# A decoder step on one core: stationary router weights, norms by chunk, light experts turned by transposes, one piece of program for a large expert's rows

## The chip, the cores and the metric

The kernel runs on one core of a Trainium2 chip. The metric is device time in microseconds (us) of one execution. Before the change the median of three runs is 1817.08 us (1814.07 to 1820.89). The engines are named as in the profile: PE (TensorE), PEld (its weight loads), DVE (VectorE), ACT (ScalarE), POOL (GpSimd), SP (SyncE, here the queue that issues the loads).

## What is computed

One step of a decoder for two groups that share all weights: 256 prompt tokens and 8 x 4 sample tokens, 288 in all, width 1024, float32. There are two layers. Each sub-layer has the same frame:

```python
def rms_norm(x, g):
    y = x * lax.rsqrt(jnp.mean(x * x, axis=-1, keepdims=True) + RMS_EPS)
    return y * g
def modulate(x, g, shift, scale):
    return rms_norm(x, g) * (1 + scale) + shift
# x += gate * f(modulate(x, ...)); shift, scale and gate come from a matmul with the conditioning vector
```

Layer 0 has attention and a recurrent mixer, then a dense SwiGLU of 2816. Layer 1 has a pooling mixer (trailing windows of 2, 4, 8 and 16 tokens, minus the token, and a linear map), then eight experts of which each token uses two:

```python
logits = h @ router_w + router_b
top_v, top_i = lax.top_k(logits, 2)
gates = softmax(top_v)
y = sum_e combine[:, e] * (silu(h @ wg[e]) * (h @ wu[e])) @ wd[e]      # 1024 x 3584 each
```

## The kernel before

Activations lie with features on the partitions: `xT`, `hT`, `yT`, `tmpT` are eight chunks of 128 features by 288 tokens (256 of the prompt, then 32 samples). The order on each engine is written out by hand, one stream of program per engine, and semaphores join them. PSUM has eight banks, handed out in turn by `Banks.open`.

**Norms.** Norm `i` is 0 (mixer), 1 (dense layer), 2 (pooling), 3 (experts). ACT squares the chunks into `tmpT` (`square_all`), PE sums them over the partitions with a matrix of ones (`mean_square`), DVE brings in the epsilon (`mean_of`, L2216), ACT takes the inverse root as exp(-0.5 ln v) (L1859, L1860) with a table load for each, and DVE multiplies all of `xT` by it into `hT` in one instruction (L2220). `modulated` then multiplies (L2228) and shifts (L2229) the samples and does the prompt chunk by chunk with one instruction each (L2232), which gives `h_ready`. PE's next matmuls wait for `h_ready`.

**Late modulation.** The matmuls of the conditioning (`ada(1, 6)` to `ada(1, 11)`) stand in PE's stream behind `mean_square(2)`. ACT copies their results (L1838), PE's `fold` waits for that copy (`ada_copied`), and the pooling matmuls come behind the folds. In ACT's stream these copies, and two of the pooling buffer (L2128), stand behind `root(2)`.

**Routing.** With norm 3 done, PE computes the logits with `hT` as weights and `routerw` (8 columns) as the moving operand: 3 blocks of tokens x 8 chunks. Then come 24 transposes of `hT` to rows (`htok`, L1806). DVE adds the bias (L2663), finds the two best, and gives `picked`; PE counts ranks by triangular matmuls (`rank_mm`), DVE numbers the tokens (L989 on), writes one-hot tables (`moe_hot`) and plans the order of the experts (`moe_plan`). PE gathers the tokens by matmuls with the tables, in two parts (`moe_gather`), the second after the plan and the second tables.

**Experts.** An expert with over 64 tokens is heavy and passes with a width of 144 or 176 (`MID`, `CAP`; `by_kind` chooses one of two bodies); one with at most 64 is light. Each has four rounds over a quarter of its 3584 hidden units. The plan pairs each heavy expert with a light one: `heavy_round`, then `light_round`, four times; the others run alone. Weights of a round fill six places in SBUF, each reloaded by SP as soon as it is used (`moe_round`, L921). In `light_round` the tokens are the weights of the array and gate and up lie in two halves of a bank; `turn` brings the product back to features on partitions, 4 pieces for part 0 and 3 for part 1, by matmuls with an identity; `turn(0)` stands between the chunks of `hidden(1)`, `turn(1)` behind `down(0)`. At the end of a heavy expert `heavy_rows` transposes its sums to rows (16 transposes, L734).

PE's plain matmuls are issued through a helper `mm` and so all show as L1128. A float32 matmul is two MATMUL records (two passes), a transpose is one.

Of the kernel before, what the change touches and what calls it, by code (L numbers as in the profile page):

```python
# [14 lines left out]
P = 128  # L15
# [173 lines left out]
class Named:  # L189
# [5 lines left out]
    def __call__(self, name):  # L195
        if name not in self.made:
# [8 lines left out]
               "mix_ready exts_zero ext_done picked top_ready placed planned numbered weighted y2 y0 y1"),  # L205
    "scalar": ("siluc c_copied lf_exp lf_ln wl_tanh gl_sigmoid kk_squared kk_rooted qk_squared qk_rooted "
               "so_copied fst_copied gn_squared gn_rooted gate_spread top_exped scaled2 scaled0 scaled1"),
    "tensor": ("c_turned vec_turned vec2_turned lf_turned last_turned um_mm so_mm fst_mm route_mm rank_mm"),
    "gpsimd": ("vrow_zero silucT_zero last_zero lf_spread hats s0t_scaled tables_zero pad_zero"),
# [75 lines left out]
def build_program(nc, a, y_p, y_s, k_p, k_s, v_p, v_s, lf_p, lf_s, st_p, st_s, sh_p, sh_s, pool_p, pool_s):  # L285

    ctx = ExitStack()
    with ctx:
# [34 lines left out]
        routerw = sb("routerw", [P, DC, NE])  # L323
# [139 lines left out]
        small = sb("small", [P, 64])  # L463

# [171 lines left out]
        def light_round(pe, mm, R):  # L636
# [15 lines left out]
            def turn(part):  # L652
                pe.wait_ge(*after("moe_act", 5 * R + 2 * part + 2))
                for j in range(PARTS[part][1]):
                    m = mm(B[TURN + part][:, HALF * j:HALF * (j + 1)], ea[0:HALF, part, P * j:P * (j + 1)],
                           ident[0:HALF, 0:HALF], True, True)
                m.then_inc(s("moe_turn"), 1)
# [272 lines left out]
        def moe_tensor(pe, mm):  # L930
# [6 lines left out]
            with pe.Fori(0, ITEMS) as i:  # L937
                held, many, light, both, x, heavy = slot_of_plan(pe, i)

                with pe.If(held + light > 0):  # L940
# [10 lines left out]
                    with pe.If(held > 0):  # L951
                        by_kind(pe, many, lambda k: heavy_rows(pe, k, heavy, ROUNDS * x + ROUNDS + ROUNDS * both))
# [173 lines left out]
        def _(pe):  # L1126
# [668 lines left out]
            b = banks.open(pe, "route", (s("logits"), 3))  # L1795
            for blk, (t0, w) in enumerate(BLK):
                for c in range(DC):
                    if blk == 0:
                        pe.wait_ge(s("h_ready"), 3 * DC + c + 1)
                    last = mm(b[0:w, NE * blk:NE * (blk + 1)], hT[:, c, t0:t0 + w], routerw[:, c, :], c == 0, c == DC - 1)  # L1800
            last.then_inc(once.give("route_mm"), 1)
            for n in range(6):
# [4 lines left out]
                last.then_inc(s("ht_mm"), 1)  # L1807

# [10 lines left out]
            last.then_inc(once.give("rank_mm"), 1)  # L1819
            pe.wait_ge(*once("gate_spread"))  # L1820
# [12 lines left out]
        def _(act):  # L1833
# [28 lines left out]
            def root(i):  # L1862
                act.wait_ge(s("ms_read"), i + 1)
                inverse_root(rstd[:, :], s("rooted"))

# [248 lines left out]
            root(1)  # L2114
            for n in range(FF // P):
# [8 lines left out]
            root(2)  # L2124
            for half in range(2):
# [13 lines left out]
            root(3)  # L2139

# [34 lines left out]
        def _(dve):  # L2175
# [38 lines left out]
            def mean_of(i):  # L2214
                dve.wait_ge(s("ms_ready"), i + 1)
                do(TS(rstd[:, :], banks[f"ms{i}"][:, 0:N], 1.0 / D, RMS_EPS, ALU.mult, ALU.add), s("ms_read"))  # L2216
                if i == 3:
                    mods_late()
                dve.wait_ge(s("rooted"), i + 1)
                do(TT(hT[:, :, :], xT[:, :, :], spread(rstd[:, :], 1, DC), ALU.mult))  # L2220
# [691 lines left out]
```

## Time and profile before

| | us |
|---|---|
| median of three runs | 1817.08 (1814.07 to 1820.89) |
| the profiled execution | 1820.28 |
| its span in the trace | 1818.4 |
| PE busy | 1672.1 (92%) |
| DVE, ACT, POOL busy | 357.4, 229.9, 91.4 |
| mean DMA rate | 264 GB/s |

The span can be cut into three: up to about 718 us the mixer, the dense layer and the pooling; from there to about 776 us the last norm and the routing; then the experts to 1791 us and the writing of the result. The rows below are from the profiled execution; times in them count from the start of its span. The granted clock (PEclk) is a share of full speed: 1.00 is 2.4 GHz and 0.50 is 1.2 GHz.

### The profile page before, as it was taken

The page shows a single profiled execution, that of the slowest core. Times are in us where ns is not written, and L with a number is a line of the kernel's source. Part 1 is how long each engine was busy: PE and PEld are TensorE (multiplying, and loading weights), DVE is VectorE, ACT ScalarE, POOL GpSimd, SP SyncE. Part 2 cuts the span into 40 slices and gives each one's busy share as a digit, 9 for nine tenths or more (in the row PEclk, how much of TensorE's full clock was granted, in tenths as well). Part 3 has the DMA queues.
Part 4 walks back from the last instruction along what each step waited for, and adds up shares of the span by engine and source line. Part 5 has one row for each costly group of instructions (what it writes and reads, how often), then busy time and mean ns, then how long its engine had stood idle before and what let it go on. Part 6 is the DMA issues. An engine that isn't in the chain of part 4 may idle for free.

```text
span 1818.4 us, 28152 instructions
## 1 busy us (share of the span) xinstructions
PE 1672.1 (92%) x11184; PEld 1229.0 (68%) x11185; DVE 357.4 (20%) x752; ACT 229.9 (13%) x458; POOL 91.4 (5%) x142
## 2 busy tenths in 40 slices
PE   5999899889999998887999999999999999999873
PEld 3677676667777765632769788688779778876321
DVE  2225753520111137600000000100000000001002
ACT  2114333210000012200100000100000100000001
POOL 5000420100000004000000000000000000000001
PEclk8999899799999998898999999999999999999987
DMA  9762234742653467079968879899999989999994
GB/s 337 260 239 93 86 94 98 244 153 93 231 185 139 162 231 255 2 274 387 393 241 328 325 266 336 317 316 386 349 340 368 345 317 342 384 349 339 394 387 178
DMA packets 234962, 480.19 MB, mean 264 GB/s; under 512 B 16319, under 2 KB 90435, under 8 KB 234755
## 3 DMA queue, kind: packets, MB, share of 16 engines
q1 hardware_dynamic: 229259, 470.47, 72.0%
q0 software_dynamic: 4080, 5.44, 1.0%
q10 hardware_dynamic: 1552, 3.28, 0.5%
q8 instruction: 52, 0.85, 0.2%
q14 instruction: 19, 0.16, 0.0%
HBM read 472.13 MB, written 7.38 MB: 264 GB/s over the span
## 4 chain that ended last, share of the span: by engine, by line
PE 80%; DMA 6%; DVE 5%; SPq 4%; issue 2%; ACT 1%; ACTq 0%; DVEq 0%
PE bank L1128 79%; DMA ring<-in_moe_w_up 5%; SPq L2821 1%; SPq L2828 1%; SPq L2803 1%; SPq L2813 1%; DMA ring<-in_w_in 1%; DVE wide L2220 0%; DVE wide L2645 0%; DMA ring<-in_state_rwkv 0%; PE bank L734 0%; PE bank L1322 0%; DVE wide L2236 0%; DVE ring L2503 0%; ACT other L767 0%
## 5 line engine op out<-in xcount | busy, mean ns | idle before, releaser
L1128 PE MATMUL bank<-wide,ring 128*128 128x144 f32 (+4 forms) x4560 | 688.1, 318 | 16.8 <-issue 7.1
L1128 PEld LDWEIGHTS bank<-wide,ring 128*128 128x128 f32 (+2 forms) x4560 | 609.4, 184 | 100.5 <-issue 31.5
L1128 PE MATMUL bank<-ring 128*64 128x512 f32 (+4 forms) x1824 | 296.3, 480 | 40.1 <-DMA ring<-in_moe_w_up 26.8
L1128 PE MATMUL bank<-other,ring 128*128 128x144 f32 (+3 forms) x1760 | 269.4, 321 | 0.0
L1128 PEld LDWEIGHTS bank<-other,ring 128*128 128x128 f32 (+1 forms) x1760 | 245.6, 187 | 23.2 <-issue 4.2
L1128 PEld LDWEIGHTS bank<-ring 128*64 128x64 f32 (+2 forms) x1824 | 120.5, 150 | 196.5 <-issue 187.7
L1128 PE MATMUL bank<-ring,other 128*64 128x512 f32 x560 | 128.0, 596 | 8.4 <-ACT other L767 8.4
L840 DVE TENSOR_TENSOR other<-other,bank 64x512 f32<-64x512 f32 (+1 forms) x40 | 24.5, 612 | 441.9 <-ACT other L764 441.9
L1128 PEld LDWEIGHTS bank<-ring,other 128*64 128x64 f32 x560 | 38.4, 137 | 75.4 <-issue 64.3
L858 DVE TENSOR_TENSOR other<-other,bank 128x288 f32<-128x288 f32 (+3 forms) x48 | 20.9, 436 | 339.2 <-PE bank L1128 313.1
L1128 PEld LDWEIGHTS bank<-const,other 64*128 64x128 f32 (+3 forms) x624 | 54.9, 166 | 36.6 <-issue 30.3
L764 ACT ACTIVATE other<-bank 64x512 f32<-64x512 f32 (+1 forms) x40 | 21.6, 540 | 394.5 <-PE bank L1128 382.6
L1128 PE MATMUL bank<-const,other 64*128 64x64 f32 (+4 forms) x624 | 62.4, 264 | 0.9 <-DVE other L840 0.6
L777 ACT ACTIVATE other<-bank 128x288 f32<-128x288 f32 (+3 forms) x48 | 18.9, 396 | 350.1 <-PE bank L1128 331.5
L1838 ACT ACTIVATE other<-bank 128x512 f32<-128x512 f32 (+6 forms) x71 | 35.5, 527 | 154.1 <-PE bank L1128 128.3
L1128 PE MATMUL bank<-ring,silucT 128*32 128x512 f32 x384 | 48.9, 637 | 5.7 <-DMA ring<-in_ada_w 5.7
L2782 POOL TENSOR_TENSOR small<-const 128x1 f32<-128x1 f32 x1 | 0.2, 192 | 1061.5 <-DMA expert_rows<-ring 1061.5
L2598 DVE TENSOR_TENSOR other<-other,bank 128x288 f32<-128x288 f32 x22 | 10.0, 454 | 163.5 <-PE bank L1128 163.5
L2119 ACT ACTIVATE other<-bank 128x288 f32<-128x288 f32 x22 | 9.0, 410 | 214.6 <-PE bank L1128 214.6
L767 ACT ACTIVATE other<-bank 128x256 f32<-128x256 f32 (+1 forms) x40 | 14.3, 357 | 157.1 <-PE bank L1128 157.1
L1128 PE MATMUL bank<-other 128*128 128x288 f32 (+3 forms) x128 | 31.9, 426 | 2.2 <-DVE wide L1095 1.1
L1128 PE MATMUL bank<-wide,const 128*128 128x288 f32 (+1 forms) x82 | 26.3, 461 | 6.4 <-DVE wide L2236 2.4
(364 smaller groups left out, 848.2 us busy)
## 6 DMA issues: line engine op xcount, KB each, us to landing
ring<-in_moe_w_gate SPq DMA_DIRECT2D x32, 2048.0 KB, 8.4
ring<-in_moe_w_up SPq DMA_DIRECT2D x32, 2048.0 KB, 12.8
ring<-in_moe_w_down SPq DMA_DIRECT2D x32, 2048.0 KB, 16.7
ring<-in_ada_w SPq DMA_DIRECT2D x24, 2048.0 KB, 10.5
ring<-in_moe_w_gate SPq DMA_DIRECT2D x32, 1536.0 KB, 11.1
ring<-in_moe_w_up SPq DMA_DIRECT2D x32, 1536.0 KB, 14.8
ring<-in_moe_w_down SPq DMA_DIRECT2D x32, 1536.0 KB, 16.5
ring<-in_w_in SPq DMA_DIRECT2D x5, 2048.0 KB, 9.1
```

The costliest lines, as they stand in the source:

```text
L764: act.activation(sg[0:HALF, part, 0:P * n], B[part][HALF:P, 0:P * n], ACT.Silu).then_inc(s("moe_silu"), 2)
L767: act.activation(eaT_few[:, j0:j0 + n, :], B[TURN + part][:, 0:n * HALF].rearrange("p (j q) -> p j q", j=n), ACT.Copy).then_inc(s("moe_sil ...
L777: act.activation(sg[:, p % 2, 0:w], B[2 * (p % 2)][:, 0:w], ACT.Silu).then_inc(s("moe_silu"), 3 if p == 3 else 1)
L840: dve.tensor_tensor(ea[0:HALF, part, 0:P * n], sg[0:HALF, part, 0:P * n], B[part][0:HALF, 0:P * n], ALU.mult)\
L858: dve.tensor_tensor(eaT[:, 2 * p:2 * p + n, 0:k], sg[:, p % 2, 0:n * k].rearrange("p (c q) -> p c q", c=n), B[2 * (p % 2) + 1][:, 0:n * k] ...
L1128: return pe.matmul(out, lhsT, rhs, start=start, stop=stop, skip_group_check=True)
L1838: me.give(act.activation(out, in_, ACT.Copy), sem)
L2598: do(TT(ffact[:, i % 2, n % 4, :], ffsilu[:, n % 2, :], banks[f"up{n}"][:, 0:N], ALU.mult), s("act_ready"))
L2803: sp.dma_start(dst, src).then_inc(s(f"slot{place_of(g)}"), 16)
L2813: sp.dma_start(dst, src).then_inc(s("small_loaded"), 16)
L2821: return sp.value_load(pages[0:1, NPG * q + j:NPG * q + j + 1], min_val=0, max_val=a["cache_fox_k"].shape[1] - 1)
L2828: sp.dma_start(dst, src).then_inc(s(sem), 16)
```

## The change

Norms 1 to 3 no longer scale all of `xT` at once. DVE multiplies the samples by their gain before the root is there, then by the root, then shifts them; each prompt chunk is one scalar-tensor-tensor step from `xT` (times gain, times root; `h_scaled`), and ACT adds the shift (`shifted`) and gives `h_ready`. The router's weights become the stationary operand, padded with zeros to 32 columns, on the four column groups of the array; DVE copies the partial sums to SBUF, and three matmuls with the constant `fold` add the groups and turn the logits to tokens by experts. Of the row transposes 4 stand between, 12 behind the logits, 8 behind the ranks. In `turn` all but the first piece are `pe.transpose`. `heavy_rows` is one body, always of width `CAP`; the copies and stores of the rows keep their two widths.

```diff
@@ names that are given once: part_copied (vector), logit_mm (tensor), routerw_zero (gpsimd) are added
-        routerw = sb("routerw", [P, DC, NE])
+        routerw = sb("routerw", [P, DC, 32])
+        router_part = tmpT[:, 0, :]
@@ light_round, turn
                 for j in range(PARTS[part][1]):
-                    m = mm(B[TURN + part][:, HALF * j:HALF * (j + 1)], ea[0:HALF, part, P * j:P * (j + 1)],
-                           ident[0:HALF, 0:HALF], True, True)
+                    out, in_ = B[TURN + part][:, HALF * j:HALF * (j + 1)], ea[0:HALF, part, P * j:P * (j + 1)]
+                    if j == 0:
+                        m = mm(out, in_, ident[0:HALF, 0:HALF], True, True)
+                    else:
+                        m = pe.transpose(out, in_, ident[0:HALF, 0:HALF])
@@ moe_tensor
-                        by_kind(pe, many, lambda k: heavy_rows(pe, k, heavy, ROUNDS * x + ROUNDS + ROUNDS * both))
+                        heavy_rows(pe, CAP, heavy, ROUNDS * x + ROUNDS + ROUNDS * both)
@@ tensor, routing
-            b = banks.open(pe, "route", (s("logits"), 3))
-            for blk, (t0, w) in enumerate(BLK):
-                for c in range(DC):
-                    if blk == 0:
-                        pe.wait_ge(s("h_ready"), 3 * DC + c + 1)
-                    last = mm(b[0:w, NE * blk:NE * (blk + 1)], hT[:, c, t0:t0 + w], routerw[:, c, :], c == 0, c == DC - 1)
+            b = banks.open(pe, "route", once("part_copied"))
+            for c in range(DC):
+                pe.wait_ge(s("h_ready"), 3 * DC + c + 1)
+                last = mm(b[32 * (c % 4):32 * (c % 4) + 32, 0:N], routerw[:, c, :], hT[:, c, :], c < 4, c >= 4)
             last.then_inc(once.give("route_mm"), 1)
-            for n in range(6):
+
+            def rows_of_h(n):
...
+            rows_of_h(0)
+            pe.wait_ge(*once("part_copied"))
+            b = banks.open(pe, "logit", (s("logits"), 3))
+            for blk, (t0, w) in enumerate(BLK):
+                last = mm(b[0:w, NE * blk:NE * (blk + 1)], router_part[:, t0:t0 + w], K("fold")[:, 0:NE], True, True)
+            last.then_inc(once.give("logit_mm"), 1)
+            for n in range(1, 4):
+                rows_of_h(n)
@@ tensor, behind the ranks
             last.then_inc(once.give("rank_mm"), 1)
+            rows_of_h(4)
+            rows_of_h(5)
@@ scalar; shifted(i) is called right behind root(i) for i = 1, 2, 3
+            def shifted(i):
+                shift = modT[i // 2][:, 24 * (i % 2):24 * (i % 2) + 8, :]
+                for c in range(DC):
+                    act.wait_ge(s("h_scaled"), DC * (i - 1) + c + 1)
+                    v = hT[:, c, 0:NP]
+                    me.give(act.activation(v, v, ACT.Identity, bias=shift[:, c, 0:1]), s("h_ready"))
@@ vector, mean_of
+                if i:
+                    hs = by_seq(hT[:, :, NP:N])
+                    do(TT(hs, by_seq(xT[:, :, NP:N]), spread(gainT[i][:, :, 1:9], 3, NT), ALU.mult))
                 dve.wait_ge(s("rooted"), i + 1)
-                do(TT(hT[:, :, :], xT[:, :, :], spread(rstd[:, :], 1, DC), ALU.mult))
+                if i == 0:
+                    do(TT(hT[:, :, :], xT[:, :, :], spread(rstd[:, :], 1, DC), ALU.mult))
@@ vector, modulated
-                do(TT(hs, hs, spread(gainT[i][:, :, 1:9], 3, NT), ALU.mult))
+                if i:
+                    do(TT(hT[:, :, NP:N], hT[:, :, NP:N], spread(rstd[:, NP:N], 1, DC), ALU.mult))
+                else:
+                    do(TT(hs, hs, spread(gainT[i][:, :, 1:9], 3, NT), ALU.mult))
                 do(TT(hs, hs, spread(mod(i, 0)[:, :, 1:9], 3, NT), ALU.add))
                 for c in range(DC):
                     v = hT[:, c, 0:NP]
+                    if i:
+                        me.give(STT(v, xT[:, c, 0:NP], gainT[i][:, c, 0:1], rstd[:, 0:NP], ALU.mult, ALU.mult), s("h_scaled"))
+                        continue
@@ vector, routing
             dve.wait_ge(*once("route_mm"))
+            do(dve.tensor_copy(router_part, banks["route"][:, 0:N]), once.give("part_copied"))
+            dve.wait_ge(*once("logit_mm"))
@@ gpsimd, at the start; sync waits for it ahead of the small loads
+            me.step(pool.memset(routerw[:, :, :], 0.0), once.give("routerw_zero"))
```

ACT's stream around the norm of the pooling, of the kernel before (L1855 squares, L1859 and L1860 the root, L2128 the pooling buffer, L1838 the copies of the late modulation):

```order
L1855 ACTIVATE wide<-wide 128x288 x8
L1859 ACT_TABLE_LOAD
L1859 ACTIVATE rstd<-rstd 128x288
L1860 ACT_TABLE_LOAD
L1860 ACTIVATE rstd<-rstd 128x288
L2128 ACTIVATE other<-bank 128x32x15 x2
L1838 ACTIVATE other<-bank 128x512 x4
L1838 ACTIVATE other<-bank 48x512 x2
```

The same place of the change (L1869 squares, L1873 and L1874 the root, L1886 the new shifts):

```order
L1869 ACTIVATE wide<-wide 128x288 x8
L1873 ACT_TABLE_LOAD
L1873 ACTIVATE rstd<-rstd 128x288
L1874 ACT_TABLE_LOAD
L1874 ACTIVATE rstd<-rstd 128x288
L1886 ACTIVATE wide<-wide,modT 128x256 x8
L2152 ACTIVATE other<-bank 128x32x15 x2
L1852 ACTIVATE other<-bank 128x512 x4
L1852 ACTIVATE other<-bank 48x512 x2
```

Eight activations stand between the root and the copies; no table load was added.

PE's stream from the router to the first gather, before (L1806 and L1827 are the transposes of `hT` and `xT`, the rows with `low` the ranks, those with `silucT` the gates of the samples):

```order
L1128 MATMUL bank<-routerw,wide 128x8 x16
L1128 MATMUL bank<-routerw,wide 32x8 x8
L1806 MATMUL bank<-const,wide 128x128 x16
L1806 MATMUL bank<-const,wide 32x128 x8
L1128 MATMUL bank<-low,const 128x8 x3
L1128 MATMUL bank<-low,const 32x8 x3
L1128 MATMUL bank<-low,const 128x8 x3
L1128 MATMUL bank<-const,silucT 32x128 x8
L1827 MATMUL bank<-const,wide 128x128 x16
L1827 MATMUL bank<-const,wide 32x128 x8
L1128 MATMUL bank<-other 128x288 x48
```

And in the change (L1809 and L1841 are the transposes):

```order
L1132 MATMUL bank<-wide,routerw 32x288 x8
L1809 MATMUL bank<-const,wide 128x128 x4
L1132 MATMUL bank<-const,wide 128x8 x2
L1132 MATMUL bank<-const,wide 32x8
L1809 MATMUL bank<-const,wide 128x128 x12
L1132 MATMUL bank<-low,const 128x8 x3
L1132 MATMUL bank<-low,const 32x8 x3
L1132 MATMUL bank<-low,const 128x8 x3
L1809 MATMUL bank<-const,wide 32x128 x8
L1132 MATMUL bank<-const,silucT 32x128 x8
L1841 MATMUL bank<-const,wide 128x128 x16
L1841 MATMUL bank<-const,wide 32x128 x8
```

24 router matmuls became 8 and 3, and the ranks stand behind 16 transposes in place of 24.

## Rows read from the trace of the kernel before

**Rows 1.** The page, chain that ended last, by engine.
```profile
PE 80%; DMA 6%; DVE 5%; SPq 4%; issue 2%; ACT 1%; ACTq 0%; DVEq 0%
```
**Rows 2.** Windows: length, PE, PEld, DVE, ACT, POOL (records), PEclk, DMA share, GB/s.
```profile
1235.68:1297.85 62.17, 61.75 (x442) 49.25 (x442) 3.58 (x7) 3.31 (x8) 0.00 (x0) 1.00 0.97 357
1715.00:1743.00 28.00, 21.92 (x109) 9.11 (x107) 1.91 (x3) 1.79 (x4) 0.00 (x0) 0.94 1.04 390
```
**Rows 3.** Timeline of PE in a pair's light round (start, us, engine, line, operation).
```profile
1290.65 1.10 PE L1128 MATMUL bank<-const,other 64*128 64x64 f32 x8
1291.68 1.51 PE L1128 MATMUL bank<-ring 128*64 128x384 f32 x8
...
1296.55 0.88 PE L1128 MATMUL bank<-const,other 64*128 64x64 f32 x6
1297.85 2.37 PE L1128 MATMUL bank<-ring,other 128*64 128x512 f32 x10 [0.42 <-ACT other L767]
```
**Rows 4.** Groups by form: PE's turns (count, then busy us, mean ns).
```profile
L1128 PE MATMUL bank<-const,other 64*128 64x64 f32 x280 | 39.6, 279 | 0.6 <-DVE other L840 0.6
```
**Rows 5.** Timeline: PE's transposes of `hT` and of `xT` in the routing.
```profile
727.67 4.73 PE L1806 MATMUL bank<-const,wide 128*128 128x128 f32 x24
...
736.00 2.84 PE L1827 MATMUL bank<-const,wide 128*128 128x128 f32 x24
```
**Rows 6.** Timeline of the dense layer's norm.
```profile
391.86 2.56 DVE L2220 TENSOR_TENSOR wide<-wide,rstd 128x2304 f32<-128x2304 f32 x1 [2.33 <-ACT rstd L1860]
...
395.38 2.67 DVE L2232 TENSOR_SCALAR wide<-wide,gainT,modT 128x256 f32<-128x256 f32 x8
...
395.94 6.37 PE L1128 MATMUL bank<-wide,ring 128*128 128x288 f32 x16 [6.97 <-DVE wide L2232]
```
**Rows 7.** Groups by form: DVE steps over a chunk of 256.
```profile
L2232 DVE TENSOR_SCALAR wide<-wide,gainT,modT 128x256 f32<-128x256 f32 x32 | 10.7, 407 | 0.1
...
L2236 DVE SCALAR_TENSOR_TENSOR wide<-wide,modT 128x256 f32<-128x256 f32 x8 | 3.9, 485 | 0.3
```
**Rows 8.** Timeline: an ACT activation over 128x256 of the last norm.
```profile
715.55 0.40 ACT L2147 ACTIVATE silucT<-modT 128x256 f32<-128x256 f32 x1
```
**Rows 9.** Timeline from the norm of the pooling to its residual.
```profile
681.20 1.01 ACT L2128 ACTIVATE other<-bank 128x480 f32<-128x480 f32 x2
...
687.62 1.23 DVE L2638 COPY other<-wide 128x2048 f32<-128x2048 f32 x1
...
696.42 2.19 PE L1128 MATMUL bank<-wide,other 128*128 128x288 f32 x8
...
703.84 0.48 DVE L2236 SCALAR_TENSOR_TENSOR wide<-bank,modT,wide 128x256 f32<-128x256 f32 x1
```
**Rows 10.** Windows: one of six alike (684 to 696) between folds and pooling.
```profile
688.00:690.00 2.00, 2.00 (x20) 1.73 (x17) 1.97 (x2) 0.60 (x1) 1.91 (x2) 1.00 0.23 76
```
**Rows 11.** Timeline of the routing.
```profile
719.82 7.92 PE L1128 MATMUL bank<-routerw,wide 128*128 128x8 f32 x48 [3.88 <-DVE wide L2232]
...
730.22 0.18 DVE L2672 TENSOR_TENSOR low<-low 128x24 f32<-128x24 f32 x1
...
732.24 1.96 PE L1128 MATMUL bank<-low,const 128*128 128x8 f32 x18
...
734.31 0.17 DVE L989 COPY low<-bank 128x8 f32<-128x8 f32 x1 [3.71 <-PE bank L1128]
```
**Rows 12.** The page's groups: PE's matmuls of 32 columns on column groups.
```profile
L1128 PE MATMUL bank<-ring,silucT 128*32 128x512 f32 x384 | 48.9, 637 | 5.7 <-DMA ring<-in_ada_w 5.7
```
**Rows 13.** Timeline of PE in the two gathers.
```profile
739.84 13.35 PE L1128 MATMUL bank<-other 128*128 128x288 f32 x50 [1.00 <-issue]
754.34 13.85 PE L1128 MATMUL bank<-other 128*128 128x288 f32 x46 [1.15 <-DVE wide L1095]
```
**Rows 14.** Windows: two microseconds of the routing.
```profile
730.00:732.00 2.00, 2.00 (x13) 1.77 (x12) 0.53 (x3) 1.47 (x3) 0.00 (x0) 0.60 0.03 8
```
**Rows 15.** The chain, ahead of the first pair's first light round.
```profile
930.31 3.48 issue
```

More of the change, by code:

```diff
@@ L204 @@
                "packed k_ready q_ready vs_ready pb_ready pk_ready um_read sas_ready ys_ready gn_centred "
-               "mix_ready exts_zero ext_done picked top_ready placed planned numbered weighted y2 y0 y1"),
+               "mix_ready exts_zero ext_done part_copied picked top_ready placed planned numbered weighted y2 y0 y1"),
     "scalar": ("siluc c_copied lf_exp lf_ln wl_tanh gl_sigmoid kk_squared kk_rooted qk_squared qk_rooted "
                "so_copied fst_copied gn_squared gn_rooted gate_spread top_exped scaled2 scaled0 scaled1"),
-    "tensor": ("c_turned vec_turned vec2_turned lf_turned last_turned um_mm so_mm fst_mm route_mm rank_mm"),
-    "gpsimd": ("vrow_zero silucT_zero last_zero lf_spread hats s0t_scaled tables_zero pad_zero"),
+    "tensor": ("c_turned vec_turned vec2_turned lf_turned last_turned um_mm so_mm fst_mm route_mm logit_mm rank_mm"),
+    "gpsimd": ("vrow_zero silucT_zero routerw_zero last_zero lf_spread hats s0t_scaled tables_zero pad_zero"),
 }
@@ L2114, in _ @@
             root(1)
+            shifted(1)
             for n in range(FF // P):
@@ L2124, in _ @@
             root(2)
+            shifted(2)
             for half in range(2):
@@ L2139, in _ @@
             root(3)
+            shifted(3)
             def gate_rows(n):
@@ L2661, in _ @@
             dve.wait_ge(*once("route_mm"))
+            do(dve.tensor_copy(router_part, banks["route"][:, 0:N]), once.give("part_copied"))
+            dve.wait_ge(*once("logit_mm"))
             for blk, (_, w) in enumerate(BLK):
-                me.give(TT(logit[0:w, blk, :], banks["route"][0:w, NE * blk:NE * (blk + 1)], routerb[0:w, :], ALU.add), s("logits"))
+                me.give(TT(logit[0:w, blk, :], banks["logit"][0:w, NE * blk:NE * (blk + 1)], routerb[0:w, :], ALU.add), s("logits"))
             dve.wait_ge(s("logits"), 3)
@@ L2808, in _ @@
                            (fbias[:, :], a["fox_f_bias"].rearrange("o h -> h o")),
-                           (routerw[:, :, :], a["moe_router_w"][0].rearrange("(c p) e -> p c e", p=P)),
+                           (routerw[:, :, 0:NE], a["moe_router_w"][0].rearrange("(c p) e -> p c e", p=P)),
                            (routerb[:, :], a["moe_router_b"].to_broadcast([P, NE])),
                            (pages[:, :], a["page_table"].rearrange("b j -> (b j)").unsqueeze(0))]
+            sp.wait_ge(*once("routerw_zero"))
             for dst, src in small_loads:
```

## The prediction

> **What bounds the kernel now.** I read the chain of waits first. It lies 80% on TensorE (PE) and 6% on DMA [rows 1], so the question for every part of the change is whether it shortens TensorE's own queue or a stretch in which TensorE stands and waits. Then the stretches of the expert stage. A round in which a heavy and a light expert run as a pair takes 62.17 us and has 61.75 us of matmul; its DMA share is 0.97, while a stretch of 28 us, about a round, of a light expert alone shows 1.04 with 21.9 us of matmul [rows 2]. So pair rounds end on TensorE, with a few us of DMA to spare (62.17 us at 357 GB/s are 22.2 MB; at the 390 GB/s of the lone rounds they would take 57 us), and lone rounds end on DMA. The eight experts have four rounds each, 32; 20 of these are light (below), so 12 are heavy ones, each with a light one beside it: 12 pair rounds and 8 lone ones. Last, the three norms and the routing: there one engine works at a time, and a saving passes straight to the end as long as what comes next is not held by something else.
>
> **Turns of the light experts.** In each light round TensorE turns 7 pieces of 64x128 by plain matmuls, two passes each. The four of part 0 begin at 1290.65 and the next matmul at 1291.68: 1.03 us, 0.258 each. The three of part 1 take 0.88 us to the end of the last, and ScalarE's copy waits for that end [rows 3]. There are 280 passes in all, so 20 light rounds [rows 4]. The change leaves the first of each part a plain matmul and makes the other five transposes. A transpose of a 128-wide piece is one pass: 24 of them in 2.84 us at full clock, 0.118 each, or 0.197 each at half clock [rows 5]. One with 64 rows has no row before; the 128-wide one is the nearest and I take 0.118. If only the second pass fell away it would be 0.129; 0.10 would be generous; above either lies only a cost of changing the mode (rival A). Part 0: 0.258 + 3 x 0.118 = 0.61, saving 0.42. Part 1: 2 x (0.258 - 0.118) = 0.28. Together 0.70 us in a light round. In 12 pair rounds TensorE is the bound: 8.4 us. In the lone rounds DMA is the cover and all is hidden but the tail after the last weights land: 0.7 us at the end of the last expert. If pair rounds were bound by DMA, nothing of the 8.4 would show; by the 57 us above there is room for 5. **9.1 us gained, ends 0 and 10.5.**
>
> **Rows of large experts.** The rows of a 144-row expert now pass through the 176-row piece: 16 transposes as before, eight of them 48 wide in place of 16. At 0.118 that is 1.9 us, and the width of 48 or 16 is the number of weights to load, not of columns that pass. One branch and a jump go, three times; I count 0, ends 0 and 1.
>
> **Norm before the dense layer.** VectorE got the root at 391.86, multiplied everything by it (2.56 us), took 0.96 us to the end of two sums on the samples, then one step a chunk; TensorE began at 395.94, 4.08 us after the root [rows 6]. Now the first multiplication on the samples is done while the root is computed, two short ones remain (2 x 0.46, with the gaps), then one scalar-tensor-tensor step of 0.485 us [rows 7] and, on ScalarE, the shift. ScalarE has no such row; an activation over 128x256 took 0.40 [rows 8]. 0.92 + 0.49 + 0.40 and two hand-overs of 0.1 are 2.0: the first chunk is ready 2.1 us earlier. The others follow at the pace of the new VectorE step. A step of the old kind was issued every 0.32 us (2.67 less one of 0.407, by 7); with 0.08 more for the longer one [rows 7], 0.41 with a margin, half of what TensorE took for a chunk there (two of 16 passes in 6.37 us). **2.1 us gained**, ends 1.5 and 4.5, the upper one if TensorE's shorter pause lets its clock stay up.
>
> **Norm before the pooling.** Here the same arithmetic would free VectorE about 1.5 us sooner: its copy waits for all eight chunks, which were complete at 687.62 [rows 9]. Counted from the root: 0.92 + 0.49 + 7 x 0.41 + 0.45 = 4.7 in place of 6.2. But ScalarE's queue decides. The two copies that started at 681.20 right behind the root, and the copies of the late modulation behind them, now stand behind the eight shifts, the last of which ends near 686.15: 5.0 us later. TensorE's folds wait for those copies, and its queue from there to the first pooling matmul at 696.42 had no pause [rows 10]; so that matmul slides to 701.4. VectorE's first residual, at 703.84 before, could start at 702.4 and meets the eight pooling outputs still running, two in 2.19 us with the tail or about 1.0 each, up to 709.3; the mean squares of the next norm stand behind them in TensorE's queue. What was gained is late again: I count **0.3 us lost**, ends 1.0 lost and 1.5 gained.
>
> **Norm and routing before the experts.** The root comes 4.08 before 719.82, at 715.75 as in the dense layer. Before: 48 passes with 8 columns, 7.92 us, to 727.74, then all 24 transposes, and only then the ranks at 732.24, although VectorE had the choice at 730.40; its next step began at 734.31 [rows 11]. Now chunks arrive from 717.75 every 0.41, the last at 720.6. Each is a matmul with 32 weights on one of four column groups. The nearest such matmuls, 512 columns wide, took 0.127 us a pass (48.9 by 384) [rows 12]; alone and at half clock a pass of 288 might take 0.5. I take 0.9 us for the last chunk: 721.5. Then the new round trip: VectorE's copy (0.5) beside four transposes (0.8), three matmuls (six passes at 7.92/48 = 0.165, and 0.25 of flight): 723.6, which is 4.1 sooner. The choice takes 2.6 as before: 726.2. Twelve transposes fit in between (725.9), so the ranks start at once; their 18 passes take 1.96 [rows 11] to 3.0 (half clock); I take 2.7. VectorE goes on at 729.1, 5.2 sooner. Does TensorE's first gather come in the way? The rest of the transposes, gates and x rows (5.7 us before, 1.3 for the eight postponed) end near 735.9 against 739.84, and some 12 us of gather later, at 748, TensorE waits for VectorE (754.34 before, 749.1 now) [rows 13]. **5.1 us gained**, ends 2.5 and 7.5. The weight slots are full and DMA rests here (share 0.03 [rows 14]), so the first reload, and with it the whole expert stage, moves along.
>
> The granted clock averages 0.60 from 730 to 732 [rows 14]: it steps from 1.2 to 2.4 GHz near 731.6, after TensorE had done nothing but these transposes since 727.67 [rows 5]. So I let transposes bring the clock up and keep it there. The Trainium skill says otherwise ("TensorE: Matmul & The Clock Gate", Part 4: PE-mode transpose): in transpose mode TensorE does not count as busy for the clock. By that rule the routing, now mostly transposes, would stay at half clock and the sum would be 11 us, not 16; the trace disagrees, with the clock just given.
>
> **Small pieces.** A clear of the router tile on POOL (some 0.3 us, at the start) and a wait for it on the load queue of SP, long met when SP gets there: 0.
>
> **Sum.** 9.1 + 0 + 2.1 - 0.3 + 5.1 = 16.0 us. The profiled execution took 1820.28 us (span 1818.4), so it would take 1804.3. The median of the three runs is 3.2 below it; from 1817.08 I forecast **1801 us**.
>
> **Rivals.** (A) The turns gain nothing, since going between plain and transpose mode four times in a round costs the array's filling each time (a tail of 0.24 us by the 0.88 of part 1 less five passes of 0.129; 1.0 against 0.7). Speaks for it: no row mixes them so finely. Against: the transposes of row group 5 began at 727.67, before the router's last pass had ended. Time: 16 - 9.1 = 7 gained, 1810, no difference that counts. (B) The clock stays low in the routing, as above, as it would if sparse work and transposes were not enough: ranks 1.0 slower, gates and x rows about 3, the gather's start 2.5; nearly all of the 5.1 goes: 1806. (C) Slower: TensorE stood 3.48 us for nothing visible ahead of the first pair's first light round, at 930.31 [rows 15], where its program jumps over the 144-row body. If with the altered body that pause came in all pair rounds, 11 x 3.48 = 38 us would be lost, 22 net: 1839; it decides from five rounds on. Against it: eleven rounds jump alike and show none. (D) More: TensorE's pauses are shorter at the dense layer and between the two gathers, the clock stays up there and gives back some 2 us each (16 passes took 6.37 us at the dense layer [rows 6], 0.40 each, against 13.35 / 50 = 0.27 in the first gather [rows 13]): 1797.
>
> **Chances.** Forecast 0.62, A 0.14, B 0.09, C 0.06, D 0.09. The range goes from 1793 (D with the better ends of pooling and routing) to 1811 (A with a little less elsewhere); beyond lie C and parts of A. A measurement of this kernel can tell about 0.5%, 9 us. Faster by more: forecast nearly whole, B and D: 0.79. Within: A and the weak ends: 0.15. Slower: C, 0.06.
>
> **What would show it.** Pair rounds of 61.4 to 61.5 us in place of 62.17, with TensorE still busy through them; lone rounds unchanged at 28 to 29 us; in each light round 0.6 us for the four turns. The dense layer's first matmul 2.0 us after the root; the pooling matmuls late by 5 us and ScalarE's eight shifts ahead of its copies; ranks 5 to 6 us closer to the root, the second gather 5 us sooner. Pair rounds that stay at 62 would show A; a clock of 0.5 from the root to the second gather, B; new pauses ahead of light rounds, C.

## The result and the profile after

The changed kernel takes 1835.14 us (median of four runs, 1833.31 to 1837.38) against 1817.7 us of the kernel before in the same comparison: a ratio of 1.0094, 95% interval 1.0077 to 1.0111. It is slower by 17 us where 16 us of gain were forecast. The profiled execution took 1836.16 us, its span is 1834.3 us, against 1818.4 before.

The chain of waits, by engine, of the changed kernel, with [rows 1] for the kernel before:

```profile
PE 81%; DMA 8%; issue 4%; SPq 3%; DVE 3%; ACT 2%; ACTq 0%; DVEq 0%
```

DVE fell from 5% to 3%: the norms and the routing did get shorter. But "issue", time in which the engine waits for nothing that the profile shows, rose from 2% to 4%. I went through the parts that the prediction named, and then to those pauses.

**Turns.** A pair round of the changed kernel in the view of windows, and PE's timeline of one light round, for [rows 2, 3]:

```profile
1289.52:1350.90 61.38, 60.96 (x438) 48.46 (x438) 3.58 (x7) 3.31 (x8) 0.00 (x0) 1.00 0.98 358
```
```profile
1221.76 0.43 PE L1132 MATMUL bank<-const,other 64*128 64x64 f32 x2
1222.03 0.35 PE L660 MATMUL bank<-const,other 64*128 64x64 f32 x3
1222.31 1.51 PE L1132 MATMUL bank<-ring 128*64 128x384 f32 x8
...
1227.18 0.43 PE L1132 MATMUL bank<-const,other 64*128 64x64 f32 x2
1227.45 0.29 PE L660 MATMUL bank<-const,other 64*128 64x64 f32 x2
1228.16 2.37 PE L1132 MATMUL bank<-ring,other 128*64 128x512 f32 x10 [0.42 <-ACT other L771]
```

The round takes 61.38 us in place of 62.17, 0.79 less, and PE is still busy through it. From the first turn to the next matmul it is 0.55 us (1222.31 - 1221.76) in place of 1.03; part 1 with ACT's copy takes 0.98 in place of 1.30.

**Dense layer's norm.** DVE's first use of the root, DVE's new step and PE's first matmul, for [rows 6]:

```profile
388.25 0.43 DVE L2258 TENSOR_TENSOR wide<-wide,rstd 128x256 f32<-128x256 f32 x1 [1.87 <-ACT rstd L1874]
...
389.17 3.26 DVE L2265 SCALAR_TENSOR_TENSOR wide<-wide,gainT,rstd 128x256 f32<-128x256 f32 x8
...
390.35 10.02 PE L1132 MATMUL bank<-wide,ring 128*128 128x288 f32 x34 [4.99 <-ACT wide L1886]
```

2.10 us from root to matmul in place of 4.08.

**Norm before the pooling.** ACT's and PE's timeline, for [rows 9]:

```profile
676.53 3.30 ACT L1886 ACTIVATE wide<-wide,modT 128x256 f32<-128x256 f32 x8 [1.54 <-DVE wide L2265]
679.74 1.00 ACT L2152 ACTIVATE other<-bank 128x480 f32<-128x480 f32 x2
...
681.36 3.55 PE L1132 MATMUL bank<-const,other 128*128 128x9 f32 x16 [4.78 <-ACT other L1852]
684.84 6.38 PE L1132 MATMUL bank<-ring,silucT 128*32 128x512 f32 x32
...
699.30 8.01 PE L1132 MATMUL bank<-wide,other 128*128 128x288 f32 x32
```

ACT's copies stand behind its eight shifts, PE's folds wait 4.78 us for them, and the pooling matmuls start 24.2 us after the root's first use (675.09), 15.0 before (696.42 - 681.40). DVE's first use of this root, and its `mean_of` of the next norm:

```profile
675.09 0.42 DVE L2258 TENSOR_TENSOR wide<-wide,rstd 128x256 f32<-128x256 f32 x1 [1.88 <-ACT rstd L1874]
...
711.30 0.46 DVE L2241 TENSOR_SCALAR rstd<-bank 128x288 f32<-128x288 f32 x1 [2.81 <-PE bank L1132]
```

From one to the other it is 36.2 us in place of 31.6 (712.96 - 681.40): 4.65 us lost.

**Routing.** PE's timeline, for [rows 11, 13]; the root's first use is at 714.09:

```profile
716.18 3.37 PE L1132 MATMUL bank<-wide,routerw 128*32 128x288 f32 x16 [1.90 <-ACT wide L1886]
...
723.66 2.75 PE L1132 MATMUL bank<-low,const 128*128 128x8 f32 x18 [1.25 <-DVE low L2709]
...
735.41 24.80 PE L1132 MATMUL bank<-other 128*128 128x288 f32 x96 [1.00 <-issue]
```

The ranks start 9.6 us after the root in place of 16.5 (732.24 - 715.75), and both gathers pass in one run of 24.80 us.

**Pauses.** The pieces of the chain of the changed kernel that are called "issue", from the expert loop on:

```profile
760.21 9.05 issue
...
872.96 1.61 issue
...
926.63 3.69 issue
...
1168.07 1.45 issue
...
1418.84 11.57 issue
...
1494.71 5.37 issue
...
1691.02 11.45 issue
```

The kernel before has 1.41 us at 1428.78, nothing like the second of the last three, and 1.46 at 1684.40. PE's timeline at the first of the three, the end of a 144-row expert:

```profile
1416.15 1.96 PE L738 MATMUL bank<-const,wide 128*128 128x128 f32 x16 [1.09 <-DVE ring L852]
1430.41 1.80 PE L1132 MATMUL bank<-wide,ring 128*128 128x144 f32 x6 [12.30 <-issue]
```

PE has done the rows of one expert, and the first matmul of the next comes 12.30 us later; the profile shows no wait for weights or tokens. On the page, section 3 has a queue of its own for the fetch of program (packets, MB, share); of the changed kernel, and of the kernel before:

```profile
q8 instruction: 64, 1.05, 0.2%
```
```profile
q8 instruction: 52, 0.85, 0.2%
```

Both come to 16.4 KB a packet; the change has twelve more, and they lie at these pauses and behind them. The same queue in the view of DMA from 1416 to 1431, ahead of it the queue that brings the weights:

```profile
q1 hardware_dynamic: 2480, 5.42, 96.5%
...
q8 instruction: 2, 0.03, 0.9%
```

From 1485 to 1570 there are seven more and from 1685 to 1730 three; the kernel before has no packet on this queue after 1240. So I take the pauses for waits for PE's own program, fetched while the weights keep the DMA engines full. Full DMA is not needed for a pause: at the entry of the loop the kernel before stands with two such packets and no weights moving.

```profile
768.19 7.72 issue
```

PE also reads the plan of the experts there, so what a fetch alone takes is not shown.

So theory M: the change moved the expert loop within PE's program. The router went from 24 matmuls of four instructions each to 11, so all behind it stands 51 instructions earlier: counted in the program as it is built, the loop's head was instruction 10222 and is 10171. In the straight program ahead of the loop, PE's trace of the kernel before has some 255 instructions from one packet to the next (9684 in the 38 steps from 28 to 730 us); I take a packet for a piece of 256 instructions. If a boundary lies between these two numbers, the loop that reached over seven pieces reaches over eight, and a piece is displaced that is needed again. The Trainium skill ("Advanced Engine Details and Errata", section ISA Cache) gives lines of 16 KB, 256 instructions, and 128 KB for TensorE; the packets agree with the first, and the second would, by an estimate, be eight pieces. It also says "Only 2 cache lines!"; against that stands the kernel before: of its loop of 1724 instructions some 1000, nearly four pieces, are passed through by the 144-row and light experts behind 1240, and these ran some 560 us without a fetch. Rival B: something in the new body of the loop, the common row piece above all, makes PE pause.

### The profile page after: what moved, and what is told of

Read it like the earlier page. It is cut to its first block, busy times and chain, and to the rows that moved or that the text cites. A ratio compares the mean times of both kernels' runs of the same rounds, so it can differ in the third digit from the quotient of the medians.

```text
span 1834.3 us, 27918 instructions
## 1 busy us (share of the span) xinstructions
PE 1656.2 (90%) x11058; PEld 1209.1 (66%) x11059; DVE 354.2 (19%) x753; ACT 239.5 (13%) x482; POOL 89.7 (5%) x143
## 4 chain that ended last, share of the span: by engine, by line
PE 81%; DMA 8%; issue 4%; SPq 3%; DVE 3%; ACT 2%; ACTq 0%; DVEq 0%
PE bank L1132 79%; DMA ring<-in_moe_w_up 6%; DMA ring<-in_ada_w 1%; SPq L2860 1%; SPq L2867 1%; DMA ring<-in_w_in 1%; PE bank L738 0%; SPq L2891 0%; ACT L1874 0%; DVE ring L2538 0%; PE bank L1326 0%; PE bank L660 0%; ACT other L771 0%; DMA ring<-in_state_rwkv 0%; ACT wide L1886 0%
## 5 line engine op out<-in xcount | busy, mean ns | idle before, releaser
L1132 PEld LDWEIGHTS bank<-const,other 64*64 64x64 f32 (+3 forms) x424 | 34.2, 160 | 40.9 <-issue 35.8
L1132 PE MATMUL bank<-const,other 64*64 64x64 f32 (+4 forms) x424 | 41.7, 263 | 5.1 <-ACT other L1852 4.8
L1132 PEld LDWEIGHTS bank<-ring,silucT 128*32 128x32 f32 x384 | 11.3, 118 | 28.5 <-issue 23.1
```

Of the source, the lines that this page charges most:

```text
L1132: return pe.matmul(out, lhsT, rhs, start=start, stop=stop, skip_group_check=True)
```

## The experiments

**1. The changed kernel, its loop moved by 64 idle instructions.** A wait that is long fulfilled does nothing; two make one instruction (128 waits, and the trace has 27982 instructions in place of 27918).

```diff
             pe.wait_ge(s("const_loaded"), 16)
+            for _ in range(128):
+                pe.wait_ge(s("const_loaded"), 16)
```

> The changed kernel with 64 more instructions on PE that do nothing (waits that are long fulfilled) at the head of its program, where PE is idle until 8.8 us; nothing else differs. Theory M (place of the loop in PE's program): PE's program comes in pieces of 256 instructions; in the changed kernel the expert loop's first instructions lie in the last 8 to 20 places of one piece and its last ones seven pieces on, in the kernel before the whole loop lies one piece less wide, and the pauses of 11.57, 5.37 and 11.45 us at the ends of expert items are fetches of a piece that another displaced. The 64 instructions move the loop's head over the boundary, so about 27 us of pauses go: 1808 us (1804 to 1812), pauses without a visible cause in the expert stage back to some 20 us, and no fetch after 1250 us. Theory B (the loop's new body itself, the common row piece or the transposes, makes PE pause): the time stays at 1835 us, the pauses too.

Measured: 1804.81 us, ratio 0.993 (0.9913 to 0.9948), 52 packets. 30 us came back. The chain's last "issue" pieces:

```profile
1167.21 1.62 issue
...
1418.07 1.54 issue
...
1670.47 1.46 issue
```

**2. The kernel before, its loop put where the change has it,** 205 idle instructions, one piece of 256 less 51.

```diff
             pe.wait_ge(s("const_loaded"), 16)
+            for _ in range(120):
+                pe.wait_ge(s("const_loaded"), 16)
...
             mean_square(1)
+            for _ in range(180):
+                pe.wait_ge(s("const_loaded"), 16)
...
             gate_rows(1)
+            for _ in range(110):
+                pe.wait_ge(s("const_loaded"), 16)
```

> The kernel before with 205 such instructions ahead of the expert loop, in three places where PE waits anyway (60 at the start, 90 behind the mean squares of the dense layer, 55 ahead of the router), so that the loop's head falls where it falls in the changed kernel, a whole piece of 256 on. Theory M: the pauses of the changed kernel appear in the old one, at the ends of the same items: slower by 20 to 30 us, about 1843 us. Theory B: none of the changed lines is in it, so it stays at 1817 us (to 1822, if the waits themselves are not all hidden).

Measured: 1849.59 us, ratio 1.0177 (1.016 to 1.0194), 31 us slower, a little over what M expected, 65 packets. The old kernel, with none of the change's lines, has the new pauses:

```profile
1429.08 11.58 issue
...
1505.95 5.31 issue
...
1704.33 11.61 issue
```

**3. The common row piece undone,** the loop's head left where the change has it.

```diff
-                        heavy_rows(pe, CAP, heavy, ROUNDS * x + ROUNDS + ROUNDS * both)
+                        by_kind(pe, many, lambda k: heavy_rows(pe, k, heavy, ROUNDS * x + ROUNDS + ROUNDS * both))
```

> The changed kernel with the rows of heavy experts again in two pieces, one for each size of expert (the common piece undone), nothing else. The loop's head stays in the same place, its end moves 47 instructions on within the same piece. Theory M: stays at 1835 us (1832 to 1839) with the same three pauses. Theory B, that the common row piece makes the pauses (they stand right behind it): about 1808 us.

Measured: 1836.95 us, ratio 1.0091 (1.007 to 1.0113), 64 packets, pauses of 11.52, 5.43 and 11.64 us at the same places. With run 2 B falls, and the row piece itself is worth nothing that shows.

**4. The kernel before, its loop's end moved over the next boundary,** with the edit of the first run in the old kernel.

```diff
             pe.wait_ge(s("const_loaded"), 16)
+            for _ in range(128):
+                pe.wait_ge(s("const_loaded"), 16)
```

> The kernel before with 64 such instructions at the head of PE's program. Its loop's head stays in its piece, its last 40 instructions move over a boundary at the end, so that the loop lies in eight pieces, and a ninth is next in line. Theory M: pauses at the ends of expert items, slower by 10 to 60 us (1827 to 1877). Theory B: 1817 us.

Measured: 1826.49 us, ratio 1.0044 (1.0028 to 1.0061), 53 packets. There is one new pause, where the program goes over from a 176-row to a 144-row expert, and none at the other ends:

```profile
1173.11 8.89 issue
...
1436.26 1.40 issue
...
1691.87 1.40 issue
```

That is just under the range that M expected, with one pause where M expected them at the ends of the experts, so "eight pieces are too many" is too coarse. Two rules were put against each other in one more run.

**5. The kernel before with 140 idle instructions,** in the places of run 2 (50, 70 and 20).

```diff
             mean_square(1)
+            for _ in range(140):
+                pe.wait_ge(s("const_loaded"), 16)
...
```

> The kernel before with 140 idle PE instructions ahead of the loop (50 at the start, 70 behind the mean squares of the dense layer, 20 ahead of the router). The loop now reaches over eight pieces of 256, as it does with 205, but its head lies in the middle of the first piece, together with the start of each round, and a round of a 144-row expert jumps over the two pieces that hold the 176-row body. Rule 1 (what counts is over how many pieces the loop reaches; eight is too many): pauses at the ends of expert items, 1840 to 1850 us and some 65 fetches, as with 205. Rule 2 (what counts is how many different pieces the rounds of one item pass through, with the one next in line; up to eight stay): no item needs more than eight, so 52 to 53 fetches, at most one longer pause where one kind of item follows another, and 1817 to 1825 us.

Measured: 1830.39 us, ratio 1.0076 (1.006 to 1.0093), 55 packets. None of the pauses at the experts' ends, and one of 4.69 us ahead of a second round (at 1240.35); the item that has it takes 8.5 us longer than before (262.45 from pause to pause, 253.95). That is rule 2 in kind, but 5 us over its range and with two or three packets more. Which piece gives way when stays open.

| kernel | loop, first to last instruction | packets | us | ratio to before |
|---|---|---|---|---|
| before | 10222 to 11946 | 52 | 1817.7 | |
| change | 10171 to 11838 | 64 | 1835.14 | 1.0094 |
| 1, change + 64 | 10235 to 11902 | 52 | 1804.81 | 0.993 |
| 2, before + 205 | 10427 to 12151 | 65 | 1849.59 | 1.0177 |
| 3, rows in two pieces | 10171 to 11885 | 64 | 1836.95 | 1.0091 |
| 4, before + 64 | 10286 to 12010 | 53 | 1826.49 | 1.0044 |
| 5, before + 140 | 10362 to 12086 | 55 | 1830.39 | 1.0076 |

These edits touch PE's stream alone, and the count of packets goes with it. Eight pieces are not all that the three dear kernels (change, 2 and 3) share: their heads also lie within the last 24 places of a piece, by the boundary that run 6 gives, and the heads of 4 and 5 do not. Which of the two makes the difference was not tested.

**6. A cheaper place for the idle instructions: the base for what follows.** In run 1 PE's first operation came at 14.0 us in place of 8.8. Here 24 stand where PE waits for the dense layer's norm.

```diff
             mean_square(1)
+            for _ in range(48):
+                pe.wait_ge(s("const_loaded"), 16)
```

> The changed kernel with 24 idle PE instructions behind the mean squares of the dense layer's norm, where PE waits some 5 us, instead of 64 at the start of the program: its loop's head lies over the boundary by 10 to 20 places. Theory M: no pauses as in the run with 64, so 1804 us (1800 to 1808); at about 0.08 us for one such instruction the 24 take 2 us of PE's wait there and cost nothing. Rival (the 64 helped by delaying PE at the start, not by the loop's place): back at 1835 us. This kernel is the base for the runs that undo one part.

Measured: 1806.58 us, ratio 0.994 (0.9926 to 0.9953), 52 packets, no pause over 1.5 us behind 1100. With the change itself (and run 3) this puts the boundary between the 10171st and the 10195th instruction.

**7. Turns plain again,** on the base.

```diff
-                    if j == 0:
-                        m = mm(out, in_, ident[0:HALF, 0:HALF], True, True)
-                    else:
-                        m = pe.transpose(out, in_, ident[0:HALF, 0:HALF])
+                    m = mm(out, in_, ident[0:HALF, 0:HALF], True, True)
```

> The base with 24 idle instructions, and the light experts' turns by plain matmuls again, as in the kernel before. Theory M: the turns gain 0.80 us in each of twelve pair rounds by the windows of the trace, so this is 9 to 10.5 us slower than the base, about 1814 us, with pair rounds of 62.2 us instead of 61.4. Rival (a shorter turn only moves the wait to the next load of weights): within 3 us of the base.

Measured: 1818.4 us, ratio 0.9999 (0.999 to 1.0008): the turns are worth 11.8 us by the medians and 10.7 by the ratios, a little over the 9 to 10.5 expected. Its heavy rounds begin 62.18 us apart:

```profile
1235.37 27.71 PE L1129 MATMUL bank<-wide,ring 128*128 128x144 f32 x224
...
1297.55 27.71 PE L1129 MATMUL bank<-wide,ring 128*128 128x144 f32 x224
```

**8. The pooling norm in its old form,** on the base: one product, scale and shift in one DVE operation, no shifts on ACT.

```diff
-                if i:
+                if i % 2:
                     hs = by_seq(hT[:, :, NP:N])
...
-            shifted(2)
```

> The base with 24 idle instructions, and the pooling norm (the third of the four) in the form of the kernel before: the whole product first, then scale and shift in one operation on DVE, no shifts on ACT. In the changed kernel the stretch from the norm's root to the router's norm took 36.2 us, in the kernel before 31.6. Theory Q (the eight shifts stand in ACT's queue ahead of the pooling buffer's and late modulations' copies, so PE's folds and the loads behind them come late): back to 31.6 us there, 4.6 us faster than the base, about 1800 us. Rival (the stretch is longer because of loads that happen to fall there): within 1 us of the base.

Measured: 1799.67 us, ratio 0.9898 (0.9883 to 0.9913). The stretch is back at 31.6 us (678.66 to 710.23).

**9. The new pooling norm with ACT's queue reordered,** on the base.

```diff
-            shifted(2)
             for half in range(2):
                 act.wait_ge(s("pb_mm"), half + 1)
...
-            for i in range(6, 10):
-                ada(1, i)
+            ada(1, 6)
+            ada(1, 7)
+            shifted(2)
+            ada(1, 8)
+            ada(1, 9)
```

> The base with 24 idle instructions, the new pooling norm kept, but ACT's eight shifts moved behind the copies of the pooling buffer and of the first two late modulations. Theory Q: the stretch from root to router's norm shrinks from 36.2 us to 31.6 to 33 us, so 1800 to 1802 us. Rival (the shifts themselves are what the pooling waits for, wherever the copies stand): the stretch stays at 36 us or grows by the 3 us of the copies, 1804 to 1808 us.

Measured: 1799.1 us, ratio 0.9899 (0.9884 to 0.9915): the best version with the new norm, 19 us faster than the kernel before and 36 faster than the change. The stretch takes 30.7 us (677.43 to 708.14). Windows from the late modulation's matmuls on (columns as in [rows 2]), first of the base, then of this kernel:

```profile
676.50:680.20 3.70, 3.70 (x34) 0.94 (x32) 1.75 (x5) 2.13 (x4) 0.00 (x0) 1.00 0.10 17
680.20:685.00 4.80, 0.02 (x4) 0.03 (x1) 4.17 (x9) 4.80 (x12) 0.45 (x1) 0.88 1.01 380
685.00:688.50 3.50, 3.50 (x18) 3.47 (x19) 3.47 (x2) 0.34 (x1) 3.43 (x1) 0.50 0.19 68
688.50:694.80 6.30, 6.30 (x34) 1.38 (x33) 6.06 (x8) 0.60 (x1) 5.86 (x6) 0.56 0.00 0
```
```profile
675.20:678.80 3.60, 3.60 (x34) 0.94 (x32) 1.65 (x5) 3.50 (x6) 0.00 (x0) 1.00 0.14 19
678.80:680.70 1.90, 1.90 (x20) 1.85 (x16) 1.90 (x6) 1.71 (x5) 0.00 (x0) 1.00 0.91 315
680.70:684.30 3.60, 3.60 (x33) 0.95 (x33) 2.37 (x5) 2.62 (x7) 1.39 (x1) 1.00 1.03 390
```

In the base PE stands for 4.8 us, and what comes behind runs at a granted clock of 0.50 and 0.56: the 16 folds take 3.5 us and not 1.9, the 32 matmuls of the modulation 6.3 and not 3.6. With the copies ahead of the shifts PE never stands and the clock stays at 1.00.

**10. The router as before,** on the kernel of run 9.

```diff
+            for blk, (t0, w) in enumerate(BLK):
+                for c in range(DC):
+                    if blk == 0:
+                        pe.wait_ge(s("h_ready"), 3 * DC + c + 1)
+                    last = mm(b[0:w, NE * blk:NE * (blk + 1)], hT[:, c, t0:t0 + w], routerw[:, c, 0:NE], c == 0, c == DC - 1)
...
+            for n in range(6):
+                rows_of_h(n)
```

> The best kernel so far (24 idle instructions, ACT's pooling copies ahead of the shifts, 1799.1 us) with the router as in the kernel before: three products with the tokens' columns as weights, no copy of a partial sum, and all six transposes of the tokens' rows ahead of the ranks. The norm ahead of it stays new. Theory R: of the 6.1 us that the stretch from the norm's root to the ranks lost, 2.0 are the norm's and 4.1 the router's, and the wait of 1.15 us between the two gathers was the router's too: 4 to 5.3 us slower, 1803 to 1804.5 us. Rival (ACT's copies of the token rows end that stretch, so an earlier logit is worth little): 1799 to 1800.5 us.

Measured: 1804.8 us, ratio 0.991 (0.9895 to 0.9926), which the intervals don't part from run 9 (0.9899). The trace does: from the root's first use to the first matmul of the experts it is 56.9 us (710.65 to 767.53), in run 9 52.15 (710.93 to 763.08). The router gave 4.7 us of that stretch. The edit moves the loop too, by 51 instructions, and there are 49 packets; but from the first matmul of the experts to the end of the span it is 1035.6 us here and 1033.5 in run 9, so the place does not explain the 4.7. The two gathers part again, as in [rows 13]:

```profile
732.06 13.66 PE L1132 MATMUL bank<-other 128*128 128x288 f32 x50 [1.00 <-issue]
746.55 13.55 PE L1132 MATMUL bank<-other 128*128 128x288 f32 x46 [0.82 <-DVE wide L1099]
```

**11. All three norms as before,** on the base; turns, router and row piece new. The edit takes back `mean_of`, `modulated` and the three calls of `shifted`.

```diff
-                if i == 0:
+                if True:
                     do(TT(hT[:, :, :], xT[:, :, :], spread(rstd[:, :], 1, DC), ALU.mult))
...
-            shifted(1)
...
-            shifted(2)
...
-            shifted(3)
```

> The changed kernel with 24 idle instructions and all three norms (dense layer, pooling, router) in the form of the kernel before; turns, router and row piece stay new. Theory N: against the best kernel (1799.1 us) the dense norm's 2.0 us and the router norm's 2.0 us come back, and the pooling stretch is 31.6 instead of 30.7 us: 4.9 us slower, 1804 us (1802.5 to 1805.5); against the kernel with only the pooling norm old (1799.7 us) 4.0 us slower. Rival (later stages wait for loads, not for the norms): 1799 to 1801 us.

Measured: 1808.69 us, ratio 0.9936 (0.9921 to 0.9951), 0.0037 or 6.7 us over run 9 by the ratios, where 4.9 were expected. The trace gives 7.7: 2.6 from the dense layer's root to the next norm's (289.52 against 286.92), 0.9 in the pooling stretch (31.57 against 30.7), and 4.2 from the router's root to the experts (713.03 to 769.36, 56.33, against 52.15). The last was put at 2.0: here too a wait stands between the two gathers, 0.76 us, and from the first to the end of the second it takes 28.05 us, in run 9 24.61 and in run 10 28.04. So the norm and the router each end this wait only together with the other; the same 3.4 us are in the 4.2 of this run and in the 4.7 of run 10, which can't be added.

## Why the prediction was wrong, step by step

- **Turns, 9.1 us: right.** 0.79 us a pair round in place of 0.70, and some 11 us when undone. DMA was not the bound: its share went from 0.97 to 0.98 and PE stayed busy, 60.96 of 61.38 us. Rival A is out.
- **Rows of large experts, 0: right for the piece itself** (run 3).
- **Dense layer's norm, 2.1 us: right,** 1.98 by the rows above. From this root to the next norm's it is 286.84 us in place of 289.54, so 2.7 in the end, inside the range.
- **Norm before the pooling, 0.3 lost: mis-sized, 4.65 lost,** beyond the range of 1.0. The queue was read rightly: the shifts ahead of ACT's copies, PE's folds late by 5 us. The step slid the pooling matmuls by those 5.0 us alone; they slid by 9.2 (24.2 - 15.0). The rest is the clock: behind the pause it was granted at 0.50, and folds and modulation took 1.6 and 2.7 us longer than in run 9. The prediction weighed the clock at the dense layer and in the routing, but not where it made PE stand anew. Runs 8 and 9 give the loss back.
- **Norm and routing, 5.1 us: right, rather more.** From the root to the ranks' start 6.9 us less; from the root to the experts' first matmul 60.2 us before (775.91 - 715.75), 53.6 in the base. The ranks did run at half clock (2.75 us, 2.7 taken), so B was half true, yet the gathers ran at 0.97. The step had kept a wait between the gathers; it is gone, and they take 24.80 us in place of 28.35 (13.35 + 1.15 + 13.85), which is D at that place. That transposes bring the clock up and keep it there, as the prediction took from [rows 5, 14], is not settled: in the change the clock fell in the window from 724 to 726 (0.64 on average), after 16 transposes among small matmuls and a wait of 1.25 us, and rose in that from 730 to 732 (0.66), after ranks, eight transposes and gates.
- **Small pieces, 0, and a sum over parts that leaves out where the program lies: this step failed.** The sum counted each operation that goes or comes and not that everything behind the router stands 51 instructions earlier. From the first expert matmul to the end of the span the kernel before took 1042.5 us (1818.4 - 775.91), the base 1033.4 and the change 1065.0. So the place cost 31.6 of the 34 us between forecast and measurement. PE's rows behind the second and the third pause:

```profile
1500.09 30.68 PE L1132 MATMUL bank<-wide,ring 128*128 128x144 f32 x224 [6.25 <-issue]
...
1702.47 2.83 PE L1132 MATMUL bank<-ring 128*64 128x512 f32 x6 [12.18 <-issue]
```

26.4 us lie in three waits for program (12.30 and 12.18 less a usual 2.15 each, and 6.25). The rest, some 5 us, lies for the most part in rounds that ran slower right behind them: the 224 matmuls behind the second pause took 30.68 us at a granted clock of 0.90, in the base the same ones 27.71 at 1.00.

- **Rival C had the right kind and the wrong place.** It took the 3.48 us of [rows 15] for a pause at a jump and priced it in every pair round, at 1839. That pause did not multiply (3.69 us after, once); the new ones stand at the ends of 144-row experts and ahead of the round behind one, and hang on the loop's place. That its 1839 is near the measured 1835 is luck. A chance of 0.06 for new pauses of this kind was too low, since the chain of the kernel before had pauses of 7.72 and 3.48 us already, with packets of program in both.

With the place mended and the pooling norm's queue in order the change takes 1799.1 us, 19 less than the kernel before in the same comparison where 16 were forecast: the queue in its new order is not part of the change, and turns, dense layer and routing gave more than the sum had.

## What to carry to other kernels

Where one engine runs a long loop of written-out program, count its instructions from the start of the program, and look at the packets of the instruction queue and at the "issue" pieces of the chain before and after every edit, also of an edit ahead of the loop. A neutral shift of a few dozen idle instructions tells such a loss from a fault of the edit itself. And where a step newly puts work ahead of what TensorE waits for, price the pause and the half clock behind it.

## What was not expected of the hardware

- Moving a loop by 24 instructions, 0.2% of PE's program, changed the time by 28 us (1806.58 against 1835.14), more than any line of the change does by its work.
- A wait with two packets of program in it, 32 KB, took 10 us more than usual while the weights' queue held 96.5% of the DMA; at the loop's entry 7.72 us passed with two packets and no weights moving, so how much of it the weights make is not shown.
- That the number of pieces held is eight fits all kernels here (seven and the next one in line: no packet behind 1240; eight and the next: twelve or thirteen more, one or three more), but it is not shown, and how the piece to give way is chosen was not found.
- An idle PE instruction took some 0.08 us: 64 of them put off PE's first operation by 5.2 us.
